# ScalarE's order of work in the first attention: the softening of the next stick-breaking unit is issued ahead of the exponential of the present one

## The chip, the cores and the metric

The kernel runs on one core of one Trainium2 chip. The metric is the device time of one execution in microseconds (us). TensorE (PE in the profile) multiplies matrices and transposes, VectorE (DVE) and ScalarE (ACT) work elementwise, GpSimd (POOL) does little here, and SyncE (SP) issues the DMAs. Each engine takes its instructions strictly in the order in which they were written, and engines wait for each other only through semaphores.

## The reference, cut to what matters

The whole program is a hybrid transformer layer (convolution, two kinds of attention, a mixture of experts) followed by two layers of a second block. The change concerns only the first attention, of 256 tokens, six heads of width 64 for each of the two kinds. For the stick-breaking kind:

```
z = (q @ k.T) * scale
strict = kpos < qpos
log_beta = log_sigmoid(z)
log_1mb  = where(strict, log_sigmoid(-z), 0)
rest     = cumsum(log_1mb, reverse=True) - log_1mb
w        = where(strict, exp(log_beta + rest), 0)
out      = w @ v
```

Since log_sigmoid(z) = z - softplus(z) and softplus(z) = max(z, 0) + ln(1 + exp(-|z|)), a unit needs three activations for the softplus (absolute value, exponential, logarithm) and one more exponential for the weights. The second kind (called fox) is an ordinary causal softmax with a forget gate, and needs one exponential per unit.

## The kernel before, in words

`attention` (line 734) is one stage. It works through 24 units: units 0 to 11 are stick-breaking, 12 to 23 are fox; each is one head and one tile of 128 queries. An even unit has 128 keys, an odd one 256. Score bank, softened scores, logits, probabilities and turned probabilities are double-buffered by the unit's parity. There is no planner: each engine's order is that of its Python loop, and what follows is written as "iteration i".

TensorE, iteration i (lines 756 to 787): the scores of unit i (line 760, without any wait; for fox units line 763 adds the causal mask); then the transposes of the probabilities of unit i-1 (line 772), which wait for `probs_ready` of that unit (line 768); then the product with the values of unit i-2 (line 782), which waits for `turned_copied` of that unit (line 778); then two "side steps" (line 787, matmuls at line 389), a quarter each of the weight chunk of an unrelated projection, `w_ada`, whose result row is turned by line 383 in every second iteration. Only then comes iteration i+1 with its scores.

VectorE, iteration i, stick-breaking unit (lines 811 to 828): it waits for `mass_ready` of unit i, then runs five operations in a chain (lines 814, 817, 820, 824, 827), the middle one a scan, and signals `logits_ready`. After these it copies out the finished product of unit i-2 (line 841).

ScalarE, iteration i (lines 848 to 886): a side copy (line 426) in every second iteration; then, for a stick-breaking unit, what the change calls soften(i): it waits for the scores of unit i, runs Abs (line 858), Exp (860) and Ln (863) and signals `mass_ready`; then it waits for `logits_ready` of unit i and runs the exponential that gives the probabilities (line 877, or 873 for fox); then it copies the transposed probabilities of unit i-1 out of PSUM (line 885). The compiled program has an ACT_TABLE_LOAD ahead of the logarithm and another ahead of the last exponential of each stick-breaking unit; the profile gives them the lines 863 and 877.

SyncE refills the weight ring as the side steps free its slots.

Of the kernel before, what the change touches and what calls it, by code (L numbers as in the profile page):

```python
# [24 lines left out]
ACT = mybir.ActivationFunctionType  # L25
# [188 lines left out]
class Builder:  # L214
# [519 lines left out]
    def attention(self, units, name, side=None):  # L734
# [4 lines left out]
        nc = self.nc  # L739
        count = len(units)  # L740
        ident = self.tab("ident")
        S_, T_, O_ = self.bank[0:2], self.bank[2:4], self.bank[4:6]
        steps = 4 * side["chunks"] if side else 0
        with ExitStack() as ctx, self.stage() as block:
            logits = self.sb(name + "_logits", [P, 2, S], ctx=ctx)
            soft = self.sb(name + "_soft", [P, 2, S], ctx=ctx)
# [5 lines left out]
            sizes = [u["key"].shape[1] for u in units]  # L752

            @block.tensor
            def _(pe):
                for i in range(count + 2):
                    if i < count:

                        u = units[i]
                        mm = nc.tensor.matmul(S_[i % 2][:, 0:sizes[i]], u["q"], u["key"], start=True,  # L760
                                              stop=not u["add"], skip_group_check=True)
                        for x, (add, c0) in enumerate(u["add"]):
                            mm = nc.tensor.matmul(S_[i % 2][:, c0:c0 + add.shape[1]], ident, add, start=False,
                                                  stop=True, skip_group_check=True)
                        mm.then_inc(self.scores_ready.sem, self.scores_ready.one())
                    if 1 <= i <= count:
                        j = i - 1
                        pe.wait_ge(self.probs_ready.sem, self.probs_ready.at(j + 1))
                        if j >= 2:
                            pe.wait_ge(self.turned_copied.sem, self.turned_copied.at(j - 1))  # L770
                        for b in range(sizes[j] // P):
                            mm = nc.tensor.transpose(T_[j % 2][:, P * b:P * b + P],
                                                     probs[:, j % 2, P * b:P * b + P], ident)
                        mm.then_inc(self.turned.sem, self.turned.one())
                    if i >= 2:
                        j = i - 2
                        nb = sizes[j] // P
                        pe.wait_ge(self.turned_copied.sem, self.turned_copied.at(j + 1))
                        if j >= 2:
                            pe.wait_ge(self.mixed_taken.sem, self.mixed_taken.at(j - 1))  # L780
                        for b in range(nb):
                            mm = nc.tensor.matmul(O_[j % 2][:, 0:HD], turned[:, j % 2, P * b:P * b + P],
                                                  units[j]["values"][b], start=(b == 0), stop=(b == nb - 1))
                        mm.then_inc(self.mixed.sem, self.mixed.one())
                    if i < count:
                        for step in range(steps * i // count, steps * (i + 1) // count):
                            self.side_step(pe, side, step)
                if side:
                    self.side_last(pe, side)
# [55 lines left out]

            @block.scalar
            def _(act):
                for i in range(count + 1):

                    for x in range(steps * (i - 1) // count // 4 if i else 0, steps * i // count // 4):  # L850
                        self.side_copy(act, nc.scalar.copy, side, x)
                    if i < count:
                        u, b, n = units[i], i % 2, sizes[i]
                        sc, pr = S_[b][:, 0:n], probs[:, b, 0:n]
                        if u["hide"] is not None:
                            sf = soft[:, b, 0:n]
                            act.wait_ge(self.scores_ready.sem, self.scores_ready.at(i + 1))
                            nc.scalar.activation(sf, sc, ACT.Abs).then_inc(self.act_step.sem, self.act_step.one())
                            act.wait_ge(self.act_step.sem, self.act_step.count)
                            nc.scalar.activation(sf, sf, ACT.Exp, scale=-1.0)\  # L860
                                .then_inc(self.act_step.sem, self.act_step.one())
                            act.wait_ge(self.act_step.sem, self.act_step.count)
                            nc.scalar.activation(sf, sf, ACT.Ln, bias=1.0)\
                                .then_inc(self.mass_ready.sem, self.mass_ready.one())
                        act.wait_ge(self.logits_ready.sem, self.logits_ready.at(i + 1))
                        if i >= 2:

                            act.wait_ge(self.turned.sem, self.turned.at(i - 1))
                        if u["hide"] is None:
                            if i >= 4:  # L870

                                act.wait_ge(self.mixed_taken.sem, self.mixed_taken.at(i - 3))
                            nc.scalar.activation(
                                pr, sc, ACT.Exp, bias=peak[:, b:b + 1], accum_out=mass[:, i % 4:i % 4 + 1])\
                                    .then_inc(self.probs_ready.sem, self.probs_ready.one())
                        else:
                            nc.scalar.activation(pr, logits[:, b, 0:n], ACT.Exp)\
                                .then_inc(self.probs_ready.sem, self.probs_ready.one())
                    if i >= 1:
                        j = i - 1  # L880
                        act.wait_ge(self.turned.sem, self.turned.at(j + 1))
                        if j >= 2:

                            act.wait_ge(self.mixed.sem, self.mixed.at(j - 1))
                        nc.scalar.copy(turned[:, j % 2, 0:sizes[j]], T_[j % 2][:, 0:sizes[j]])\
                            .then_inc(self.turned_copied.sem, self.turned_copied.one())
# [1644 lines left out]
```

## Time and profile before

| what | value |
|---|---|
| time, median of 3 runs | 2995.98 us (2994.02 to 3001.19) |
| the profiled execution, its own time | 3000.2 us |
| its span in the trace | 2998.2 us |
| the stick-breaking part of the first attention | from about 168 to 231 us of the span |
| the fox part of it | from about 231 to 274 us |
| busy in the whole span | PE 83%, DVE 32%, ACT 24%, POOL 5% |

The times of the trace are counted from the start of its span. Busy time is what an engine's instructions took, without waits. The stage in question is some 4% of the span, and the engine with the largest busy share in the whole program need not be the one that sets its length.

### The profile page before, as it was taken

To read this page: it belongs to the slowest core of one execution; us is meant where nothing else is said; L and a number is where in the kernel's file an instruction comes from. 1 tells how busy PE (TensorE), PEld (TensorE's weight loads), DVE (VectorE), ACT (ScalarE), POOL (GpSimd) and SP (SyncE) were. 2 spreads that over 40 slices of the span, in tenths; PEclk is the share of its full clock that TensorE was granted. 3 is DMA by queue.
4 is the path that set the end of the run, shared out by engine and by line. 5 is a ranking of instruction groups with operands and counts; after the bars stand their busy time and mean duration, and the time that the engine had idled before them with its cause. 6 is when DMAs were issued, how large, how long until landed. Compare 5 with 4: busy or idle time off the path is not lost. (4 is left out here: it accounts for less than half of the span.)

```text
span 2998.2 us, 36559 instructions
## 1 busy us (share of the span) xinstructions
PE 2479.0 (83%) x14494; PEld 1604.4 (54%) x14494; DVE 951.3 (32%) x1731; ACT 710.9 (24%) x1176; POOL 153.6 (5%) x165
## 2 busy tenths in 40 slices
PE   5967799888888888888796668869999697766997
PEld 3845643333333333333783226658787495345997
DVE  1442411111111111111315545454343322545654
ACT  2364211110111011111222115242121322134333
POOL 0100000000000000000000550000000000400000
PEclk9955789999999999999896889989999897788999
DMA  8633679999999999999226220222332124312562
GB/s 252 168 99 98 227 277 386 387 387 387 387 387 387 387 387 387 387 387 383 82 78 208 80 84 1 57 57 81 98 106 68 55 87 139 127 50 57 157 185 81
DMA packets 448820, 605.80 MB, mean 202 GB/s; under 512 B 14688, under 2 KB 251296, under 8 KB 448320
## 3 DMA queue, kind: packets, MB, share of 16 engines
q1 hardware_dynamic: 448704, 604.16, 58.6%
q8 instruction: 84, 1.38, 0.2%
q14 instruction: 32, 0.26, 0.0%
HBM read 603.06 MB, written 1.05 MB: 201 GB/s over the span
## 5 line engine op out<-in xcount | busy, mean ns | idle before, releaser
L1606 PE MATMUL bank<-moe_ring,moe_x 128*64 128x512 f32 (+1 forms) x1920 | 346.3, 595 | 65.0 <-DMA moe_ring<-in_w_mlp 65.0
L1740 DVE TENSOR_SCALAR moe_glu<-bank 128x256 f32<-128x256 f32 x64 | 27.2, 425 | 877.3 <-PE bank L1606 877.3
L1889 PE MATMUL bank<-ff_xhi,ff_whi 128*128 128x512 f32 (+1 forms) x704 | 238.6, 339 | 42.0 <-DVE ff_xlo L606 38.0
L1606 PEld LDWEIGHTS bank<-moe_ring,moe_x 128*64 128x64 f32 (+1 forms) x1920 | 111.9, 126 | 295.2 <-issue 295.2
L1889 PE MATMUL bank<-ff_xhi,ff_wlo 128*128 128x512 f32 (+1 forms) x704 | 238.1, 338 | 0.0
L1889 PE MATMUL bank<-ff_xlo,ff_whi 128*128 128x512 f32 (+1 forms) x704 | 237.9, 338 | 0.0
L666 PE MATMUL bank<-pr_whi,pr_xhi 128*128 128x256 f32 (+1 forms) x688 | 195.8, 285 | 37.9 <-DVE pr_xlo L606 37.9
L666 PE MATMUL bank<-pr_wlo,pr_xhi 128*128 128x256 f32 (+1 forms) x688 | 195.5, 284 | 0.0
L666 PE MATMUL bank<-pr_whi,pr_xlo 128*128 128x256 f32 (+1 forms) x688 | 195.4, 284 | 0.0
L466 DVE TENSOR_TENSOR ff_wlo<-ring,ff_whi 128x2048 fp32r<-128x2048 f32 (+2 forms) x76 | 152.7, 2009 | 120.8 <-ACT ff_whi L457 118.7
L1681 ACT ACTIVATE moe_sig<-moe_glu 128x256 f32<-128x256 f32 x64 | 26.7, 416 | 626.1 <-DVE moe_glu L1740 626.1
L1889 PEld LDWEIGHTS bank<-ff_xhi,ff_whi 128*128 128x128 f32 x704 | 135.0, 192 | 57.6 <-issue 27.4
L457 ACT CAST ff_whi<-ring 128x2048 fp32r<-128x2048 f32 (+2 forms) x76 | 127.2, 1674 | 150.4 <-PE bank L1945 119.1
L666 PEld LDWEIGHTS bank<-pr_whi,pr_xhi 128*128 128x128 f32 x688 | 134.1, 195 | 40.9 <-issue 40.8
L1606 PE MATMUL bank<-moe_ring,moe_hid 128*64 128x512 f32 (+1 forms) x640 | 116.5, 595 | 33.3 <-DMA moe_ring<-in_w_mlp 33.3
L1889 PEld LDWEIGHTS bank<-ff_xhi,ff_wlo 128*128 128x128 f32 x704 | 135.0, 192 | 13.8
L1889 PEld LDWEIGHTS bank<-ff_xlo,ff_whi 128*128 128x128 f32 x704 | 134.9, 192 | 13.8
L466 DVE TENSOR_TENSOR pr_wlo<-ring,pr_whi 128x2048 fp32r<-128x2048 f32 (+1 forms) x34 | 73.6, 2166 | 206.2 <-ACT pr_whi L457 206.2
L1606 PE MATMUL bank<-ring,moe_x 128*64 128x512 f32 (+1 forms) x640 | 116.4, 596 | 25.2 <-DMA ring<-in_w_mlp 24.8
L666 PEld LDWEIGHTS bank<-pr_wlo,pr_xhi 128*128 128x128 f32 x688 | 134.1, 195 | 0.1
L666 PEld LDWEIGHTS bank<-pr_whi,pr_xlo 128*128 128x128 f32 x688 | 134.0, 195 | 0.0
L1945 PE MATMUL bank<-ff_hid_hi,ff_whi 128*128 128x512 f32 (+1 forms) x352 | 120.5, 342 | 12.4 <-PEq L235 12.4
(370 smaller groups left out, 4024.3 us busy)
## 6 DMA issues: line engine op xcount, KB each, us to landing
moe_ring<-in_w_mlp SPq DMA_DIRECT2D x256, 1024.0 KB, 14.2
ring<-in_w_mlp SPq DMA_DIRECT2D x128, 1024.0 KB, 14.2
ring<-in_w_ada SPq DMA_DIRECT2D x144, 512.0 KB, 4.7
ring<-in_w_ffn_in SPq DMA_DIRECT2D x88, 512.0 KB, 5.1
ring<-in_w_in SPq DMA_DIRECT2D x60, 512.0 KB, 5.4
ring<-in_w_ffn_out SPq DMA_DIRECT2D x48, 384.0 KB, 3.2
ring<-in_w_out SPq DMA_DIRECT2D x24, 512.0 KB, 4.2
ring<-in_w_ffn_out SPq DMA_DIRECT2D x16, 256.0 KB, 3.4
```

The costliest lines, as they stand in the source:

```text
L457: self.nc.scalar.copy(bufs[0][:, x % depth, 0:kn, 0:width], src)\
L466: self.nc.vector.tensor_tensor(bufs[1][:, x % depth, 0:kn, 0:width], src, bufs[0][:, x % depth, 0:kn, 0:width].bitcast(F32), ALU.subtract)\
L666: mm = nc.tensor.matmul(out, a, b, start=(k == 0 and term == 0), stop=(k == KC - 1 and term == 2))
L1606: mm = nc.tensor.matmul(out[o][c:c + n_cols, :], lhs[:, k, c:c + n_cols], self.moe_piece(4 * o + 2 * h + m)[:, k % 4, :], start=(o >= 4 an ...
L1681: nc.scalar.activation(sig[:, q % 2, :], glu[:, q % 2, :], ACT.Sigmoid, scale=SWIGLU_ALPHA)\
L1740: nc.vector.tensor_scalar(g, u[:, 0, :], SWIGLU_LIMIT, None, ALU.min).then_inc(glus.sem, 1)
L1889: mm = nc.tensor.matmul(self.bank[2 * (f % 4) + side][:, 0:width], w[:, k, :], xp[:, k, :], start=(k == 0 and term == 0), stop=(k == KC - ...
L1945: mm = nc.tensor.matmul(self.bank[d][:, 0:width], w[:, k - k0, :], hp[:, k, :], start=(k == 0 and term == 0), stop=(k == fp - 1 and term = ...
```

## The change

ScalarE's four lines of softening become a function soften(i), called once ahead of the loop for unit 0, and in iteration i for unit i+1, ahead of the wait for the logits of unit i. For a fox unit, or beyond the last, it issues nothing. TensorE's, VectorE's, GpSimd's and SyncE's programs are not touched, nor is any operation, size or buffer.

```diff
             @block.scalar
             def _(act):
+                def soften(i):
+
+                    if i >= count or units[i]["hide"] is None:
+                        return
+                    b, n = i % 2, sizes[i]
+                    sc, sf = S_[b][:, 0:n], soft[:, b, 0:n]
+                    act.wait_ge(self.scores_ready.sem, self.scores_ready.at(i + 1))
+                    nc.scalar.activation(sf, sc, ACT.Abs).then_inc(self.act_step.sem, self.act_step.one())
+                    act.wait_ge(self.act_step.sem, self.act_step.count)
+                    nc.scalar.activation(sf, sf, ACT.Exp, scale=-1.0)\
+                        .then_inc(self.act_step.sem, self.act_step.one())
+                    act.wait_ge(self.act_step.sem, self.act_step.count)
+                    nc.scalar.activation(sf, sf, ACT.Ln, bias=1.0)\
+                        .then_inc(self.mass_ready.sem, self.mass_ready.one())
+
+                soften(0)
                 for i in range(count + 1):
 
                     for x in range(steps * (i - 1) // count // 4 if i else 0, steps * i // count // 4):
                         self.side_copy(act, nc.scalar.copy, side, x)
+                    soften(i + 1)
                     if i < count:
                         u, b, n = units[i], i % 2, sizes[i]
                         sc, pr = S_[b][:, 0:n], probs[:, b, 0:n]
-                        if u["hide"] is not None:
-                            sf = soft[:, b, 0:n]
-                            act.wait_ge(self.scores_ready.sem, self.scores_ready.at(i + 1))
-                            nc.scalar.activation(sf, sc, ACT.Abs).then_inc(self.act_step.sem, self.act_step.one())
-                            act.wait_ge(self.act_step.sem, self.act_step.count)
-                            nc.scalar.activation(sf, sf, ACT.Exp, scale=-1.0)\
-                                .then_inc(self.act_step.sem, self.act_step.one())
-                            act.wait_ge(self.act_step.sem, self.act_step.count)
-                            nc.scalar.activation(sf, sf, ACT.Ln, bias=1.0)\
-                                .then_inc(self.mass_ready.sem, self.mass_ready.one())
                         act.wait_ge(self.logits_ready.sem, self.logits_ready.at(i + 1))
                         if i >= 2:
 
```

## Rows read from the trace of the kernel before

**Rows 1.** Busy times by stretch, 168 to 231 us, all engines.

```profile
core 0: us, PE busy (x) PEld busy (x) DVE busy (x) ACT busy (x) POOL busy (x), PEclk, DMA share, GB/s
168.00:231.00 63.00, 39.44 (x190) 22.97 (x190) 25.44 (x71) 50.13 (x88) 0.00 (x0) 0.52 0.29 94
```

**Rows 2.** Waits, 167.5 to 231 us: waiter, releaser, us in total, times, longest.

```profile
PE bank L772 <- ACT b_probs L877: 21.3, 11, 3.2
ACT b_probs L877 <- DVE b_logits L827: 11.4, 12, 1.4
```

**Rows 3.** Lines 863 and 877: count, ns min/median/max, first and last start.

```profile
L863 ACT ACT_TABLE_LOAD  x12: 1283/1283/1283, 169.1 to 226.2; - x12
L877 ACT ACT_TABLE_LOAD  x12: 1283/1283/1283, 170.8 to 227.9; - x12
```

**Rows 4.** Timeline of units 0 and 1: start us, duration us, instruction, idle before.

```profile
168.97 0.70 PE L760 MATMUL bank<-b_qk 64*128 64x256 f32 x2
...
170.77 1.28 ACT L877 ACT_TABLE_LOAD   x1
...
172.54 0.31 ACT L877 ACTIVATE b_probs<-b_logits 128x128 f32<-128x128 f32 x1 [0.49 <-DVE b_logits L827]
172.76 0.36 ACT L858 ACTIVATE b_soft<-bank 128x256 f32<-128x256 f32 x1
...
173.59 1.28 ACT L863 ACT_TABLE_LOAD   x1
174.32 0.79 PE L760 MATMUL bank<-b_qk 64*128 64x128 f32 x2
...
174.88 0.42 ACT L863 ACTIVATE b_soft<-b_soft 128x256 f32<-128x256 f32 x1
175.31 1.28 ACT L877 ACT_TABLE_LOAD   x1
```

**Rows 5.** Timeline of a repeating pair of units, from unit 1's exponential on.

```profile
177.89 0.42 ACT L877 ACTIVATE b_probs<-b_logits 128x256 f32<-128x256 f32 x1 [1.29 <-DVE b_logits L827]
...
178.62 0.29 ACT L858 ACTIVATE b_soft<-bank 128x128 f32<-128x128 f32 x1
...
180.89 1.28 ACT L877 ACT_TABLE_LOAD   x1
...
181.06 1.22 PE L760 MATMUL bank<-b_qk 64*128 64x256 f32 x2
...
182.74 0.31 ACT L877 ACTIVATE b_probs<-b_logits 128x128 f32<-128x128 f32 x1 [0.57 <-DVE b_logits L827]
...
183.21 0.39 ACT L858 ACTIVATE b_soft<-bank 128x256 f32<-128x256 f32 x1
...
185.42 0.79 PE L760 MATMUL bank<-b_qk 64*128 64x128 f32 x2
185.79 1.28 ACT L877 ACT_TABLE_LOAD   x1
```

**Rows 6.** Timeline of units 10 and 11 and the passage to fox units.

```profile
224.90 0.31 ACT L877 ACTIVATE b_probs<-b_logits 128x128 f32<-128x128 f32 x1 [0.56 <-DVE b_logits L827]
...
228.03 0.43 DVE L814 SCALAR_TENSOR_TENSOR b_soft<-bank,b_soft 128x256 f32<-128x256 f32 x1 [3.03 <-ACT b_soft L863]
228.17 0.64 PE L763 MATMUL bank<-tables 128*128 128x128 f32 x2
...
230.60 0.42 ACT L877 ACTIVATE b_probs<-b_logits 128x256 f32<-128x256 f32 x1 [1.37 <-DVE b_logits L827]
...
231.07 0.69 PE L772 MATMUL bank<-tables,b_probs 128*128 128x128 f32 x2 [2.27 <-ACT b_probs L877]
...
234.78 0.64 PE L763 MATMUL bank<-tables 128*128 128x128 f32 x2
...
235.21 0.42 PE L772 MATMUL bank<-tables,b_probs 128*128 128x128 f32 x1
```

**Rows 7.** DMA queue of SyncE: issue, us until the last landed, transfer.

```profile
331.20 12.58 SPq L1321 DMA_DIRECT2D moe_ring<-in_w_mlp  x8
```

## The prediction, made before the changed kernel was run

> **What bounds the kernel now.** The page's shares say little here, since they are means over a span of 2998.2 us and the change touches one stage. I read four views. First the busy times of the stretch that holds the twelve stick-breaking units: in 63.00 us ScalarE is busy for 50.13, TensorE for 39.44, VectorE for 25.44 [rows 1]. ScalarE is the busiest. TensorE's granted clock stands at 0.52 there, the lower of its two levels (1.2 GHz). Second the waits: ScalarE waits 11.4 us in all, twelve times, always for VectorE's logits, and TensorE waits 21.3 us for ScalarE's probabilities [rows 2]. So today the loop is ScalarE, VectorE, ScalarE, in series, and TensorE follows. Third the counts: each unit costs two table loads of 1.283 us, one for the logarithm and one for the last exponential [rows 3]. Fourth, the timeline of a pair: from one exponential of unit 0 to that of unit 10 it takes 224.90 - 172.54 = 52.36 us [rows 4, 6], which is ten units at 5.24.
>
> What the reader is to see in that timeline besides is where TensorE's scores come. The exponential of unit 1 starts at 177.89; the scores that TensorE issues behind it, in its next iteration, are those of unit 3, from 181.06 to 181.06 + 1.22 = 182.28 [rows 5]. TensorE has to see the probabilities of unit i-1 before it can turn them, and only behind that, behind a product and behind two side steps, does it come to the scores of unit i+1. Today nobody minds: ScalarE asks for the scores of unit 3 only at 183.21 [rows 5], 0.93 us after they are there.
>
> **The change part by part.** Nothing is added or removed: 12 times three activations and 24 table loads stay, no DMA moves, VectorE, TensorE and the queues keep their orders. What moves is soften(i+1), from behind the exponential of unit i to ahead of it.
>
> *What it takes off.* VectorE's five operations for unit i now run beside soften(i+1), so the 11.4 us of waits [rows 2] go, all but a little at unit 11. Of VectorE's chain the second table load already covered 1.28 us; the change can win only those 11.4.
>
> *The wait that it adds.* In iteration i ScalarE stands before the exponential of unit i with a wait for the scores of unit i+1. These scores stand, on TensorE, behind the transposes of unit i-1, and those behind the exponential of unit i-1. So a ring closes that was open: exponential of i-1, TensorE's whole iteration i (transposes, product, side steps), scores of i+1, soften(i+1), exponential of i. Queued behind the waiting Abs are the exponential of i, the copy of the turned probabilities and the side copy; TensorE waits for the first two. It is no deadlock, since the scores of i+1 need nothing later than iteration i-1 of ScalarE. I write T(i) for the start of the exponential of unit i.
>
> Scores after T: for even i-1 they end 185.42 + 0.79 - 182.74 = 3.47 us after T(i-1), for odd i-1 181.06 + 1.22 - 177.89 = 4.39 us after [rows 5] (the wider scores make the difference, and a turned row of the side projection, line 383). TensorE's own work between the two is in both kernels the same, so both numbers carry over. I add 0.03 us for the semaphore, from the first scores of the stage to the first Abs.
>
> Soften with its loads: from the start of Abs to the end of the second table load it is 180.89 + 1.28 - 178.62 = 3.55 us at 128 columns and 185.79 + 1.28 - 183.21 = 3.86 at 256 [rows 5]; with 0.02 until the next instruction starts, 3.57 and 3.88. The second load, which today hides under VectorE, is now in the ring in full; VectorE, which starts when Ln ends and needs at most 230.60 - 228.03 = 2.57 us [rows 6], has long finished.
>
> The steps are therefore 3.47 + 0.03 + 3.57 = 7.07 us from an even unit to the next, and 4.39 + 0.03 + 3.88 = 8.30 from an odd one: 15.37 a pair, where today it is 10.5.
>
> *The start.* Soften(0) runs as before, its Ln ending by 170.77, where today a load follows [rows 4]. Now comes soften(1), whose scores ended at 168.97 + 0.70 = 169.67 [rows 4]. Abs and Exp take 173.59 - 172.76 = 0.83 us, a load with Ln behind it 175.31 - 173.59 = 1.72 [rows 4]. Its Exp follows a Ln, so it needs a load of its own, 1.29 with the gap, and the exponential of unit 0 another: T(0) = 170.77 + 0.83 + 1.29 + 1.72 + 1.29 = 175.90, where today it is 172.54. This load is one that unit 11 no longer needs, so there are still 24. Then the scores of unit 2 end 174.32 + 0.79 - 172.54 = 2.57 after T(0) [rows 4] (no product yet), so T(1) = T(0) + 2.57 + 0.03 + 3.57 = 182.07. Then five steps of 8.30 and four of 7.07: T(10) = 182.07 + 41.50 + 28.28 = 251.85. Today it is 224.90 [rows 6]: 26.95 us later.
>
> *The end.* There is nothing to soften for unit 12, so the exponential of unit 11 starts as soon as VectorE is done: 2.57 after Ln(11), whose end lies 1.30 before T(10), thus at T(10) + 1.27. What is late next is TensorE alone: its mask additions for unit 12 start 228.17 - 224.90 = 3.27 after T(10) [rows 6], and the transposes of unit 11 can follow 235.21 - 234.78 = 0.43 behind, as they do between fox units [rows 6], at T(10) + 3.70 = 255.55. Today ScalarE lets them start only at 231.07 [rows 6]. From here on the fox part is TensorE's chain, the same in both. The stage ends 255.55 - 231.07 = 24.5 us later.
>
> *What follows the stage* waits for it at stage ends: the first weights of the experts are issued at 331.20, with a later stage [rows 7], so no transfer runs ahead to absorb the delay, and none was waited for in this stage, so slower steps gain nothing from DMA either. The shift goes to the end in full.
>
> The sum: against the profiled execution's own 3000.2 us (span 2998.2) it gives 3024.7. The median of the runs shown, 2995.98, is 4.2 lower, and by it the forecast is 2995.98 + 24.5 = 3020.5 us.
>
> **The bounds.** A load in its new place might cost other than 1.28. In the trace the next activation starts 174.88 - 173.59 = 1.29 us after the load's start [rows 4], and behind a Ln the load itself waits 175.31 - 174.88 - 0.42 = 0.01 us, so 0 to 0.02 us on each side; I take what the rows have. The Trainium skill, page "ScalarE: Activation LUTs", section "What ACT_TABLE_LOAD costs", gives 1283 ns for the load, as here, and about 1380 ns of drain for every switch besides. The rows leave no room for a drain of that size; if one appeared in the ring now that no VectorE time covers it, the sum by the page would be some 24 times 1.38, or 33 us, higher. The scores might come earlier than I reckon if TensorE's clock rose: at the stage's first scores, before it fell, 256 columns took 0.70 against 1.22 [rows 4, 5]. The modelled ends of matmuls leave perhaps 0.1 us a step either way, so 1 us in ten.
>
> **The rivals.**
>
> *The ring does not close (faster).* If the scores of i+1 were there whenever ScalarE comes to them, only ScalarE's own work would count. Ten steps to T(10) lose their waits for VectorE, 11.4 less 0.49 and 1.37 for units 0 and 11, so 9.5 us; the start costs 175.90 - 172.54 = 3.4; and the end gives back 231.07 - 224.90 - 3.70 = 2.5 [rows 2, 4, 6]. That is 8.6 us faster, 2987.4. For it speaks that ScalarE is the busiest engine and idles 11.4 us. Against it: the scores would have to end within 0.7 us of T(i-1), when ScalarE is free (178.62 - 177.89), and they end 3.47 to 4.39 after [rows 5]. It decides only if TensorE's order is not that of its loop. 4 in 100.
>
> *Same.* The delay is absorbed, by expert weights that stream as the long part of the kernel and might be fetched during it, or the change is void because the compiled order is as before: 2996. Against it stand the weights' issue in a later stage [rows 7], and that the three activations have really moved in the text. 3 in 100.
>
> *A smaller loss, by the clock.* If TensorE ran at its higher level, a step would give back up to 0.52 us in the scores (1.22 - 0.70) [rows 4, 5] and, by estimate, as much again in the side steps, so some 9 us over ten steps: 3011. But its clock is at 0.52 with 39.44 us busy in 63.00 [rows 1], and it will be busy as long in some 87. 3 in 100.
>
> *A larger loss, by a third table load a unit*, should loads be placed otherwise once the order differs: ten more in the ring at 1.28, 3033. The sequence Exp, Ln, Exp in the ring is the one of today. 3 in 100.
>
> **How the numbers follow.** The forecast itself has 87 in 100. A measurement of this kernel can tell about 0.3%, 9 us, from no change; slower by more has 87 + 3 + 3 = 93, same 3, faster 4. The range goes from 3014, into the smaller loss, to 3028: the runs of before spread over -2 to +5 us about their median, and the steps add 1 us of their own.
>
> **What would show it.** In the changed kernel's waits, Abs (softening) waits for TensorE's scores about ten times, for 3.0 us after even units and 3.7 after odd ones, 33 us in all; the wait of the exponential for VectorE is gone; the exponentials of a pair lie 15.4 us apart instead of 10.5; 24 table loads; the transposes of unit 11 stand at 255.5. VectorE's first operation follows Ln as before. Wrong would be: Abs without waits, a pair at 10 us or less, or fox units whose step differs from before.

## The result and the profile after

The changed kernel takes 3023.8 us (median of 4 runs, 3021.31 to 3025.98), the kernel before 2995.85 (median of 4). The ratio is 1.0090, 95% interval 1.0073 to 1.0108: slower by 0.9%. The forecast was 3020.5 us, range 3014 to 3028. The profiled execution has a span of 3019.3 us, its own time is 3021.31.

The first view is that of busy times, over the stretch that ends where TensorE turns to the fox units (columns as in [rows 1]).

```profile
168.00:255.60 87.60, 38.77 (x188) 22.59 (x189) 26.45 (x71) 51.68 (x89) 0.00 (x0) 0.52 0.18 60
```

But for a few operations at the end of the stretch the work is that of [rows 1], TensorE 38.77 us busy against 39.44 and ScalarE 51.68 against 50.13, but it takes 87.60 us instead of 63. The granted clock is 0.52 as before. So the time is waiting, and the waits from 167 to 256 us say for what (columns as in [rows 2]).

```profile
PE bank L772 <- ACT b_probs L884: 48.1, 11, 6.5
ACT b_soft L855 <- PE bank L760: 33.4, 11, 3.6
...
ACT b_probs L884 <- DVE b_logits L827: 0.8, 1, 0.8
```

The lines have moved with the edit: 855 is Abs, 857 and 860 are Exp and Ln of the softening, 884 the last exponential, 892 the copy. ScalarE's wait for VectorE has gone from 11.4 us to 0.8, as the change means it to, and the softening now waits for TensorE's scores, 33.4 us, where before only unit 0's did (1.43 us, the row of the first Abs further down). TensorE in turn waits 48.1 us for ScalarE, from 21.3 [rows 2]. The table loads by line, with count and ns, answer to [rows 3]:

```profile
L857 ACT ACT_TABLE_LOAD  x1: 1283/1283/1283, 171.7 to 171.7; - x1
...
L860 ACT ACT_TABLE_LOAD  x12: 1283/1283/1283, 169.8 to 249.3; - x12
...
L884 ACT ACT_TABLE_LOAD  x11: 1283/1283/1283, 175.2 to 251.1; - x11
```

Still 24. The timeline, first the start of the stage (answers to [rows 4]), then from unit 1's exponential over one pair (answers to [rows 5]):

```profile
169.20 0.28 ACT L855 ACTIVATE b_soft<-bank 128x128 f32<-128x128 f32 x1 [1.42 <-PE bank L760]
...
176.48 0.31 ACT L884 ACTIVATE b_probs<-b_logits 128x128 f32<-128x128 f32 x1
...
182.64 0.42 ACT L884 ACTIVATE b_probs<-b_logits 128x256 f32<-128x256 f32 x1
...
183.11 0.69 PE L772 MATMUL bank<-tables,b_probs 128*128 128x128 f32 x2 [4.06 <-ACT b_probs L884]
...
183.59 0.52 PE L782 MATMUL bank<-b_tok,b_turned 128*128 128x64 f32 x2
...
183.91 0.96 PE L383 MATMUL bank<-tables,line 128*128 128x1 f32 x4
...
184.80 1.08 PE L389 MATMUL bank<-ring,cond 128*32 128x256 f32 x8
...
185.81 1.22 PE L760 MATMUL bank<-b_qk 64*128 64x256 f32 x2
187.06 0.38 ACT L855 ACTIVATE b_soft<-bank 128x256 f32<-128x256 f32 x1 [3.58 <-PE bank L760]
...
189.64 1.28 ACT L884 ACT_TABLE_LOAD   x1
...
190.94 0.31 ACT L884 ACTIVATE b_probs<-b_logits 128x128 f32<-128x128 f32 x1
...
193.62 0.79 PE L760 MATMUL bank<-b_qk 64*128 64x128 f32 x2
194.45 0.28 ACT L855 ACTIVATE b_soft<-bank 128x128 f32<-128x128 f32 x1 [2.94 <-PE bank L760]
...
198.00 0.42 ACT L884 ACTIVATE b_probs<-b_logits 128x256 f32<-128x256 f32 x1
```

From 182.64 on these rows are to be read as one chain, down the page (the softening's Exp, Ln and first load, between 187.06 and 189.64, are not shown): the exponential of unit 1 releases the transposes (772), behind them stand on TensorE the product (782), the turned row (383), the side step (389) and only then the scores (760); Abs (855) starts 0.03 us after these end, having waited 3.58, and the exponential of unit 2 ends the round, 8.30 us after that of unit 1. The next round takes 7.06. The end of the stage, and the expert weights (answers to [rows 6, 7]):

```profile
252.35 0.31 ACT L884 ACTIVATE b_probs<-b_logits 128x128 f32<-128x128 f32 x1
...
253.70 0.42 ACT L884 ACTIVATE b_probs<-b_logits 128x256 f32<-128x256 f32 x1 [0.78 <-DVE b_logits L827]
...
255.62 0.63 PE L763 MATMUL bank<-tables 128*128 128x128 f32 x2
...
256.04 0.64 PE L772 MATMUL bank<-tables,b_probs 128*128 128x128 f32 x2
...
295.77 0.64 PE L763 MATMUL bank<-tables 128*128 128x128 f32 x2
...
355.97 12.45 SPq L1328 DMA_DIRECT2D moe_ring<-in_w_mlp  x8
```

The expert weights are issued at 355.97, which was 331.20 [rows 7]: 24.8 us later, 0.7 of it from before the stage, as the next rows show.

**A measure for the stage.** A whole run scatters by several us, and the stage starts at a slightly different moment in each execution. So I measure in every trace from the stage's first Abs to the mask additions of its last unit. In the kernel before these rows are:

```profile
168.51 0.28 ACT L858 ACTIVATE b_soft<-bank 128x128 f32<-128x128 f32 x1 [1.43 <-PE bank L760]
...
270.85 0.64 PE L763 MATMUL bank<-tables 128*128 128x128 f32 x2
```

That is 102.34 us before, and 295.77 - 169.20 = 126.57 after: 24.2 us more.

In the comparisons below two executions lie far from the others and are left out of the ratios, though not of the medians: one of the 23 of the kernel before took 3105.44 us at a granted clock of 0.789, and one of the six with the scores one unit ahead took 8236.67 us; no run here explains either.

### The profile page after: what moved, and what is told of

The parts are those of the page before. It is cut to its first block and busy times, and to the rows that moved or that the text cites. A ratio compares the mean times of both kernels' runs of the same rounds, so it can differ in the third digit from the quotient of the medians.

```text
span 3019.3 us, 36559 instructions
## 1 busy us (share of the span) xinstructions
PE 2476.3 (82%) x14494; PEld 1604.6 (53%) x14494; DVE 952.5 (32%) x1731; ACT 712.5 (24%) x1176; POOL 153.5 (5%) x165
## 5 line engine op out<-in xcount | busy, mean ns | idle before, releaser
L1952 PE MATMUL bank<-ff_hid_hi,ff_whi 128*128 128x512 f32 (+1 forms) x352 | 121.6, 345 | 12.3 <-PEq L235 12.3
```

The source lines that it names most:

```text
L1952: mm = nc.tensor.matmul(self.bank[d][:, 0:width], w[:, k - k0, :], hp[:, k, :], start=(k == 0 and term == 0), stop=(k == fp - 1 and term = ...
```

## The experiments

The theory: the wait for the scores closes a ring through ScalarE and TensorE, that is, each of the two waits for work of the other that itself waited for it. The rival: the table load that VectorE's chain used to cover, and loads in their new place, are what costs. All of the runs at a glance, "ten units" being from the exponential of unit 0 to that of unit 10, "pair" the period in the middle of the stage, "stage" the measure above; the ratio is that of the times to the kernel before, with its 95% interval.

| kernel | ten units | pair | stage | against before | ratio |
|---|---|---|---|---|---|
| before | 52.36 | 10.54 | 102.34 | | |
| changed | 75.87 | 15.36 | 126.57 | +24.2 | 1.0090 (1.0073 to 1.0108) |
| changed, again | 75.88 | 15.36 | 126.58 | +24.2 | 1.0074 (1.0061 to 1.0087) |
| scores behind the transposes | 56.83 | 11.36 | 107.53 | +5.2 | 0.9999 (0.9990 to 1.0008) |
| scores one unit ahead | 42.92 | 8.64 | 93.63 | -8.7 | 0.9958 (0.9945 to 0.9970) |
| TensorE's order alone | 52.38 | 10.54 | 102.35 | 0.0 | 1.0003 (0.9994 to 1.0012) |
| changed, no loads | 48.88 | 9.95 | 95.03 | -7.3 | 0.9970 (0.9960 to 0.9980) |
| before, no loads | 41.11 | 8.37 | 88.91 | -13.4 | 0.9962 (0.9948 to 0.9976) |

**The changed kernel once more**, unchanged, beside the others.

> The changed kernel once more, for its size. The theory (the new wait for the scores closes a ring ScalarE, TensorE, ScalarE) gives 24.5 us over the kernel before, the same in every execution, all of it inside the stage; the first runs gave 28. If the rest is the scatter of the clock in later stages, the difference of medians lies anywhere between 21 and 28 and the stage itself is 24.6 to 24.9 us longer as in the first trace.

Measured: 3021.72 us (3020.3 to 3025.1, 5 runs) beside 3000.24 for the kernel before, 21.5 more, where the first comparison had 28. The stage is the same to 0.01 us:

```profile
169.52 0.28 ACT L855 ACTIVATE b_soft<-bank 128x128 f32<-128x128 f32 x1 [1.42 <-PE bank L760]
...
296.10 0.64 PE L763 MATMUL bank<-tables 128*128 128x128 f32 x2
```

So the 24.2 us are fixed and the difference of 28 to 21.5 comes from outside the stage, most of it from the kernel before, whose median was 2995.85 us in four runs and 3000.24 in 23. One program scatters like that: in its first trace the changed kernel needs 1583.09 us from 1436.21 to its end, in the second 1586.58 from 1436.42. Where such scatter can sit, a later stretch shows, a part of the second block's linear attention from one DMA issue to the next, in the kernel before and in the changed one:

```profile
2555.47:2605.09 49.62, 36.70 (x181) 16.43 (x182) 27.70 (x41) 6.92 (x11) 19.01 (x14) 0.72 0.46 148
```

```profile
2579.37:2626.18 46.81, 33.91 (x181) 15.14 (x182) 27.70 (x41) 6.92 (x11) 18.97 (x14) 0.77 0.49 157
```

The same 181 matmuls, in stretches 2.8 us apart, at a granted clock of 0.72 and 0.77: in one of the two executions TensorE stood longer at the lower level. The edit touches nothing there. The changed kernel's profiled span of 3019.3 us, only 21.1 above the 2998.2 of before, contains this and more of its kind (2321.85 to 2484.45 before takes 162.60 us at a granted clock of 0.92, the same work after 159.72 at 0.93).

**Scores behind the transposes.** ScalarE's order as changed; of TensorE's iteration the scores move ahead of the product and the side steps.

```diff
                         mm.then_inc(self.turned.sem, self.turned.one())
+                        if i + 1 < count and units[i + 1]["hide"] is not None:
+                            scores(i + 1, False)
                     if i >= 2:
                         j = i - 2
```

(scores is the code of lines 759 to 765 as a function; units 0 and 1 are issued ahead of the loop, fox units keep their place.)

> ScalarE's order as in the changed kernel; TensorE issues the scores of stick-breaking unit i+1 right behind the transposes of unit i-1, ahead of the product of i-2 and the two side steps. Ring theory: the scores end 1.55 us after T(i-1) for even i-1 and 2.3 for odd, so the steps are 5.15 and 6.2 us, a pair 11.35 instead of 15.37; unit 10 is then 7.7 us later than before, and with the 2.5 that the end gives back the kernel is 5 us slower than before, about 3001. Rival (what costs is the second table load that VectorE's chain no longer covers, and loads in the new place): TensorE's order changes nothing, the time stays at that of the changed kernel, 3021 to 3024.

Measured: 3000.27 us (11 runs), the kernel before 3000.24; the stage 5.2 us longer, a pair 201.46 - 190.10 = 11.36. The timeline:

```profile
190.10 0.31 ACT L894 ACTIVATE b_probs<-b_logits 128x128 f32<-128x128 f32 x1
...
190.86 0.79 PE L762 MATMUL bank<-b_qk 64*128 64x128 f32 x2
...
191.69 0.28 ACT L865 ACTIVATE b_soft<-bank 128x128 f32<-128x128 f32 x1 [1.03 <-PE bank L762]
...
195.25 0.42 ACT L894 ACTIVATE b_probs<-b_logits 128x256 f32<-128x256 f32 x1
...
201.46 0.31 ACT L894 ACTIVATE b_probs<-b_logits 128x128 f32<-128x128 f32 x1
```

The scores end 1.55 us after the exponential instead of 3.47, Abs waits 1.03 instead of 2.94, and the step is 5.15, each as the ring has it. Loads, their place and ScalarE's order are those of the changed kernel, so 19 of its 24.2 us are TensorE's product and side steps standing between the probabilities and the next scores. The rival forecast no change and falls as the sole cause. The whole runs show less than the stage, 0 instead of 5 us, and the interval of the ratio, -3.0 to +2.4 us, does not hold the 5.2. So outside the stage these runs came out shorter than the kernel before. Their one trace does not say where: it is that of the longest of the eleven (3009.71 us), and against the kernel before it is 5.4 us longer in the experts' part and 3.2 shorter behind it. That the rest is scatter is therefore not shown; for what the edit does to the stage I go by the stage.

**Scores one unit ahead.** ScalarE's order as changed; TensorE issues the scores of unit i+1 at the top of iteration i and waits only for the logits whose bank they overwrite.

```diff
                 for i in range(count + 2):
-                    if i < count:
...
+                    if i + 1 < count and units[i + 1]["hide"] is not None:
+                        scores(i + 1, True)
+                    if i < count and units[i]["hide"] is None:
+                        scores(i, False)
```

with, in scores, `if wait and i >= 2: pe.wait_ge(logits_ready, at(i - 1))`.

> ScalarE's order as in the changed kernel; TensorE issues the scores of stick-breaking unit i+1 at the top of iteration i, ahead of the transposes of unit i-1, and waits only for the logits of unit i-1, whose bank it overwrites. Ring theory: the ring is open, ScalarE alone counts, a pair takes 8.6 us, and the kernel is 8 to 9 us faster than before: 2987. Rival (uncovered table loads): 3021 to 3024. Third possibility: the scores, behind TensorE's product and side steps of the iteration before, still come up to 0.5 us late in each step, then a pair is 9 to 9.5 us and the gain 4 to 6 us.

Measured: 2987.96 us, ratio 0.9958 (0.9945 to 0.9970). The stage is 8.7 us shorter than before, against 8 to 9 expected. The whole runs gain 12.3 us (9 to 16.5 by the interval), more than the stage gives. In the one trace 2.1 us of the rest lie right behind the stage: from its end to the first expert weights it takes 58.23 us against 60.35 in the kernel before, for the same 240 matmuls, with TensorE 35.79 us busy at a granted clock of 0.79 against 39.73 at 0.70. Whether that comes with the order or with the execution no run here shows. The timeline:

```profile
192.50 0.31 ACT L893 ACTIVATE b_probs<-b_logits 128x128 f32<-128x128 f32 x1
...
192.96 0.28 ACT L864 ACTIVATE b_soft<-bank 128x128 f32<-128x128 f32 x1
...
196.52 0.42 ACT L893 ACTIVATE b_probs<-b_logits 128x256 f32<-128x256 f32 x1
...
201.14 0.31 ACT L893 ACTIVATE b_probs<-b_logits 128x128 f32<-128x128 f32 x1
```

and the waits of the stretch up to unit 11:

```profile
ACT b_soft L864 <- PE bank L762: 1.4, 1, 1.4
...
ACT b_probs L893 <- DVE b_logits L836: 0.8, 1, 0.8
```

Abs has no idle time in front of it; its one wait, 1.4 us, is unit 0's, as in the kernel before, and the 0.8 us for VectorE are unit 11's. In between ScalarE is never idle, and a pair takes 8.64 us. With both loads uncovered just as in the changed kernel this version beats both kernels: uncovered loads alone do not make a loss. The third possibility, scores up to 0.5 us late in each step, did not occur. The change was half of a good one.

**TensorE's order alone.** TensorE as in the last run, ScalarE as in the kernel before.

> ScalarE's order as in the kernel before, TensorE's order as in the run with the scores one unit ahead. Ring theory: before, the scores were never waited for, so this alone does nothing: the kernel before within 1 us, pair 10.5 us. Rival (the gain of the run with scores ahead would come from TensorE's order itself): as fast as that run.

Measured: 3000.78 us (11 runs), ratio 1.0003 (0.9994 to 1.0012), the stage 102.35 us against 102.34. The timeline at one unit:

```profile
183.93 0.79 PE L762 MATMUL bank<-b_qk 64*128 64x128 f32 x2 [0.94 <-DVE b_logits L836]
```

```profile
183.91 0.31 ACT L886 ACTIVATE b_probs<-b_logits 128x128 f32<-128x128 f32 x1 [0.57 <-DVE b_logits L836]
...
190.34 0.29 ACT L867 ACTIVATE b_soft<-bank 128x128 f32<-128x128 f32 x1
```

The scores start 0.02 us after the exponential instead of 2.68 [rows 5], and it helps nobody, since ScalarE asks for them 5.6 us after they are there. Either half alone gives nothing or a loss, both together a gain of 8.7 us.

**No table loads, new order and old.** In both kernels the softening's last activation becomes an exponential, so the softplus is left out and no load stands between the activations of the units; all waits stay.

```diff
-                    nc.scalar.activation(sf, sf, ACT.Ln, bias=1.0)\
+                    nc.scalar.activation(sf, sf, ACT.Exp, bias=0.0)\
```

> The changed kernel with the softening's logarithm replaced by an exponential, so that no table load remains between the activations of a unit (the softplus is left out and the output changes). Ring theory: each step loses two loads, 2.57 us: 4.5 and 5.7 us, a pair 10.2 us, and the new order is still slower than the old one in the same form, by more than with loads, since there ScalarE, VectorE, ScalarE takes 3.3 + 4.6 us or so. Rival (uncovered loads cost the time): without loads the new order is no slower than the old one in this form, or faster by VectorE's chain.

> The kernel before with the same replacement of the logarithm by an exponential (the softplus is left out and the output changes). The first load of each unit goes (1.28 us); the second lay under VectorE's chain, which now shows in full: for a unit of 128 columns Abs, Exp, Exp 0.95 us, VectorE 1.77, then 0.47 to 0.73 of exponential and copies: 3.3; for 256 columns 1.24 + 2.57 + 0.5: 4.3 to 4.6; a pair about 7.8 us instead of 10.5, if TensorE's own work (some 6.6 us a pair) allows. The kernel about 14 us faster than before, and some 12 us faster than the new order without loads.

Measured: 2990.4 us for the new order, 2986.55 for the old, beside 2999.97. The stages are 95.03 and 88.91: without loads the new order is still 6.1 us slower than the old one. The waits, first of the new order, then of the old:

```profile
ACT b_soft L855 <- PE bank L760: 33.6, 12, 3.6
```

```profile
ACT b_probs L877 <- DVE b_logits L827: 27.0, 12, 2.7
```

The wait for the scores is that of the changed kernel (33.4), so it does not come from the loads. But the loss is a quarter of what it was. That is a miss: the first expectation has it larger than with loads, the second at some 12 us. And it is a part of the rival that holds: there is a loss without loads, but most of its size runs through them. In the new order the four loads of a pair stand in the ring in full and taking them out gives 15.36 - 9.95 = 5.41 us; in the old one it gives only 10.54 - 8.37 = 2.17, since half of them lay under VectorE. The shares do not add up to 24.2: moving the scores forward takes 19 us off the loss and taking the loads out 18. The length of the ring is the sum of both, and there is a loss only as far as that sum exceeds what the old order takes. I had put the old order without loads at 7.8 us a pair; it is 8.37. Of the 0.57 us more, 0.29 is there because TensorE too comes late, and some 0.2 because the waits for VectorE are 1.86 and 2.66 us where I had reckoned 1.77 and 2.57:

```profile
188.31 0.38 ACT L858 ACTIVATE b_soft<-bank 128x256 f32<-128x256 f32 x1 [0.29 <-PE bank L760]
...
192.25 0.42 ACT L877 ACTIVATE b_probs<-b_logits 128x256 f32<-128x256 f32 x1 [2.66 <-DVE b_logits L827]
...
200.61 0.42 ACT L877 ACTIVATE b_probs<-b_logits 128x256 f32<-128x256 f32 x1 [2.66 <-DVE b_logits L827]
```

The old order waits 2.66 us for VectorE there, not the 1.36 it waits with loads (the 1.30 between them is the load that VectorE's chain had hidden), and 0.29 for the scores.

## Why the prediction was right

- *What bounds the kernel before*: ScalarE, VectorE, ScalarE in series, the scores unheeded. The run with TensorE's order alone shows that the scores were not waited for.
- *Scores after T*: 3.47 and 4.39 us. Measured 193.62 + 0.79 - 190.94 = 3.47 and 185.81 + 1.22 - 182.64 = 4.39.
- *Steps*: 7.07 and 8.30. Measured 198.00 - 190.94 = 7.06 and 190.94 - 182.64 = 8.30. The numbers carried over, as TensorE's work between the two events is the same and its granted clock was 0.52 in both traces.
- *The start*: unit 0's exponential 7.39 us after the first Abs (175.90 - 168.51); measured 176.48 - 169.20 = 7.28. The extra load ahead of unit 1's Exp is there (line 857, x1), and unit 11 has none.
- *Unit 10*: 26.95 us later; measured, both counted from the first Abs, (252.35 - 169.20) - (224.90 - 168.51) = 26.76.
- *The end*: mask additions 3.27 and transposes 3.70 us behind unit 10; measured 3.27 and 3.69. The exponential of unit 11 comes 1.35 us after that of unit 10, for 1.27. The fox part, from the first mask additions to the last, takes 40.15 us instead of 42.68, which is the 2.5 given back.
- *What follows*: the shift passes through in full, 24.8 us at the issue of the expert weights, 0.7 of which the stage already started with.
- *The waits*: about ten, 3.0 us after even units and 3.7 after odd ones, 33 us in all. Measured 33.4 us in eleven, one of them the 1.42 of unit 0 that was there before; the other ten, 32.0 us, are 2.94 after even and 3.58 after odd units, with 2.30 for the first.
- *The drain*: the page "ScalarE: Activation LUTs" of the Trainium skill, section "What ACT_TABLE_LOAD costs", would have added some 1380 ns to each load. The next activation begins 190.94 - 189.64 = 1.30 us after a load's start, and four loads taken out of the ring gave back 5.41 us, 1.35 each. The load's own 1283 ns agrees; the traces show no drain beside it.
- *The sum*: 24.5 us against 24.2 in the stage. That the median of the first comparison was 28 higher and that of the second 21.5 lies outside the stage, and the range had room for it. How near the total of 3020.5 us came to a median is in part chance, since it rests on the 2995.98 us of three runs: from the profiled execution the prediction had 3024.7, and the medians of the changed kernel were 3023.8 and 3021.72.

The rival of a ring that does not close was priced at 8.6 us faster, and with TensorE's order set right that is what the stage gives (8.7). What the prediction did not say is how much of the loss hangs on the loads: in its sum they stood as 2.57 of 7.07 or 8.30 us, and without them the loss is 6.1.

## What to carry to other kernels

When an engine's work for the next item is moved ahead of its work for the present one, find where its input for the next item is issued on the other engine, and what of the present item stands in front of that in the same queue; if anything there waits for the present item, the move closes a ring, and its period is both engines' work in series, to be added up from the rows of before. The producer's order has to be moved by the same one step; either half alone gives nothing or a loss. Price what the move uncovers as well: here a table load that another engine's chain had hidden.

## What the runs showed of the hardware

- A stretch with the same 181 matmuls took 2.8 us more in one trace than in another, with the granted clock at 0.72 and 0.77. Once it was more, in the experts' part, with the same 5150 matmuls; first the kernel before, then the run with the scores behind the transposes:

```profile
331.20:1411.55 1080.35, 936.47 (x5150) 398.75 (x5150) 150.82 (x497) 126.17 (x286) 0.00 (x0) 0.98 1.02 375
```

```profile
338.46:1424.21 1085.75, 942.01 (x5150) 401.13 (x5150) 150.73 (x497) 126.29 (x286) 0.00 (x0) 0.97 1.01 374
```

That is 5.4 us in a part that the edit does not touch, so an effect of 5 us on a stage of this kernel is better read from the stage itself than from medians of whole runs.
- In the stretch of the stick-breaking units TensorE was granted 0.52 with 39 us of work in 63 and with 39 in 88.
- A table load took 1.283 us each time and no more beside it than the 0.01 to 0.02 us to the next activation. In the ring it cost its full time (5.41 us for the four of a pair), and next to nothing where ScalarE waited for VectorE anyway (2.17 us for the four, of which two lay there).
